# Layer norms placed beside the neighbouring stages, and RG-LRU's scan and row products split into stretches

## The edit

- Norms: the mean and the mean square both come from matmuls with a matrix of 1/1024, the first of them straight from the bf16 copy of `h`. VectorE subtracts the mean (from PSUM) and multiplies by the reciprocal root; GpSimd has no part any more. ScalarE writes gain times value plus bias into `hb`; `h` itself keeps the value without gain and bias, and the next stage's residual additions apply `ALPHA` times gain, and `ALPHA` times bias.
- Tiles 0 to 2 of a norm run during the last units of the stage ahead, tiles 3 and 4 during the first units of the stage behind. The MLP takes its first ten and last ten units in another order (`MLP_ORDER`), and some weights are loaded earlier.
- RG-LRU: the row products and the scan run in five stretches, one per tile, each scan taking its start value from the last column of the stretch before; those of a block lie beside the next block's units. The convolution's first product moves from VectorE to ScalarE. The output projection of the first four blocks is spread over seven steps.
- The store has four staging buffers and three PSUM places; VectorE copies most tiles.

```diff
+MLP_ORDER = ([(0, 0), (0, 1), (0, 2), (1, 0), (1, 1), (0, 3), (0, 4), (1, 2), (1, 3), (1, 4)]
+             + [(f, t) for f in range(2, 6) for t in range(5)]
+             + [(6, 0), (6, 1), (6, 2), (7, 0), (7, 1), (6, 3), (7, 2), (6, 4), (7, 3), (7, 4)])
...
+        self.pe_ln(3, 3)
+        for k in range(4):
+            turn(k)
+        self.pe_ln(3, 4)
+        for k in range(4, 17):
+            turn(k)
...
+        self.act_ln_sums(3, 3)
+        self.act_ln_root(3, 3)
+        self.act_ln_sums(3, 4)
+        self.act_ln_out(3, 2)
+        self.act_ln_root(3, 4)
+        self.act_ln_out(3, 3)
+        self.act_ln_out(3, 4)
+        for k in (13, 15):
+            out(k)
...
+    def act_ln_sums(self, L, t):
         act, got, put = self.act, self.got, self.put
+        c0, w = WIDE[t]
+        act.wait_ge(*got(*self.ln_last(L, t)))
+        hv = self.h32[:, :, c0:c0 + w]
+        act.e.copy(out=self.hb[:, :, c0:c0 + w], in_=hv).then_inc(*put("ln_x", L, t))
+        if t:
+            act.wait_ge(*got("ln_p", L, t - 1))
+        elif L == 0:
+            act.wait_ge(*got("rg_y", 7, 4))
+        elif L == 2:
+            act.wait_ge(*got("gl_ds0", 10))
+        act.e.activation(out=self.l_sq[:, :, 0:w], in_=hv, func=AF.Square).then_inc(*put("ln_q", L, t))
+    def pe_ln(self, L, t):
         pe, got, put = self.pe, self.got, self.put
+        w = WIDE[t][1]
+        p1, p2 = self.ln_banks(L, t)
+        pe.wait_ge(*got("ln_x", L, t))
+        if L == 1 and t == 3:
+            pe.wait_ge(*got("ml_r", 39, 3))
+        elif L == 1 and t == 4:
+            pe.wait_ge(*got("ml_h", 39, 7))
+        elif t:
+            pe.wait_ge(*got("ln_d", L, t - 1))
+        elif L == 0:
+            pe.wait_ge(*got("rg_ue", 39))
+        elif L == 1:
+            pe.wait_ge(*got("ml_sadd", 31))
+        elif L == 2:
+            pe.wait_ge(*got("gl_fa", 59))
+            pe.wait_ge(*got("gl_gs", 59, 0))
+        else:
+            pe.wait_ge(*got("ln_d", 2, 4))
+        for c in range(8):
+            pe.e.matmul(p1, lhsT=self.onesb[:, :], rhs=self.hb[:, c, WIDE[t][0]:WIDE[t][0] + w], start=c == 0, stop=c == 7)
+        pe.wait_ge(*got("ln_q", L, t))
+        for c in range(8):
+            i = pe.e.matmul(p2, lhsT=self.onesb[:, :], rhs=self.l_sq[:, c, 0:w], start=c == 0, stop=c == 7)
+        i.then_inc(*put("ln_p", L, t))
+    def act_ln_root(self, L, t):
         act, got, put = self.act, self.got, self.put
+        w = WIDE[t][1]
+        rs = self.l_rs[t % 2][:, 0:w]
+        act.wait_ge(*got("ln_p", L, t))
+        if t:
+            act.wait_ge(*got("ln_v", L, t - 1))
+        elif L == 2:
             act.wait_ge(*got("gl_ds1", 11))
+        act.e.activation(out=self.l_tmp[:, 0:w], in_=self.ln_banks(L, t)[0], func=AF.Square).then_inc(*put("ln_t", L, t))
+        act.wait_ge(*got("ln_v", L, t))
+        act.e.activation(out=rs, in_=rs, func=AF.Ln, bias=LN_EPS).then_inc(*act.own())
+        act.wait_ge(*act.prev())
+        act.e.activation(out=rs, in_=rs, func=AF.Exp, scale=-0.5).then_inc(*put("ln_r", L, t))
+    def dve_ln_centre(self, L, t):
         dve, got, put = self.dve, self.got, self.put
+        c0, w = WIDE[t]
+        p1, p2 = self.ln_banks(L, t)
+        dve.wait_ge(*got("ln_t", L, t))
+        if L == 0 and t < 2:
+            dve.wait_ge(*got("rg_xrb", 39))
+        if t >= 2:
+            dve.wait_ge(*got("ln_z", L, t - 2))
+        dve.e.tensor_tensor(out=self.l_rs[t % 2][:, 0:w], in0=p2, in1=self.l_tmp[:, 0:w], op=ALU.subtract).then_inc(*put("ln_v", L, t))
+        hv = self.h32[:, :, c0:c0 + w]
+        dve.wait_ge(*got("ln_q", L, t))
+        dve.e.tensor_tensor(out=hv, in0=hv, in1=p1.unsqueeze(1).broadcast_to([128, 8, w]), op=ALU.subtract).then_inc(*put("ln_d", L, t))
+    def dve_ln_scale(self, L, t):
+        dve, got, put = self.dve, self.got, self.put
+        c0, w = WIDE[t]
+        hv = self.h32[:, :, c0:c0 + w]
+        dve.wait_ge(*got("ln_r", L, t))
+        dve.wait_ge(*got("ln_d", L, t))
+        dve.e.tensor_tensor(out=hv, in0=hv, in1=self.l_rs[t % 2][:, 0:w].unsqueeze(1).broadcast_to([128, 8, w]),
+                            op=ALU.mult).then_inc(*put("ln_z", L, t))
+    def act_ln_out(self, L, t):
+        act, got, put = self.act, self.got, self.put
+        c0, w = WIDE[t]
+        g, b = self.ln_cols(L)
+        act.wait_ge(*got("ln_z", L, t))
+        for c in range(8):
+            hc = self.h32[:, c, c0:c0 + w]
+            i = act.e.activation(out=hc if L == 3 else self.hb[:, c, c0:c0 + w], in_=hc, func=AF.Identity,
+                                 scale=self.pcol[:, PC["ln1g"] + g + c:PC["ln1g"] + g + c + 1],
+                                 bias=self.pcol[:, PC["ln1g"] + b + c:PC["ln1g"] + b + c + 1])
+        i.then_inc(*put("ln_h", L, t))
+    def ln_residual(self, L, c):
+        g, b = self.ln_cols(L)
+        return self.dc("ln", g + c), self.dc("ln", b + c)
...
+            gp.wait_ge(*got("rg_pg", 39))
+            self.gp_mlp_load1(0, 0)
+            self.gp_mlp_load2(0, 0)
+            gp.wait_ge(*got("rg_po", 1, 4, 7))
+            self.gp_mlp_load1(0, 1)
+            self.gp_mlp_load2(0, 1)
             self.gp_states_vm(0)
+        else:
+            gp.wait_ge(*got("gl_pw", 59, 7))
+            self.gp_mlp_load2(1, 1)
...
         up(0)
+        self.pe_ln(L, 3)
+        for x in range(40):
+            if x + 1 < 40:
                 up(x + 1)
+            if x == 1:
+                self.pe_ln(L, 4)
+            if x in (35, 36, 38):
+                self.pe_ln(L + 1, {35: 0, 36: 1, 38: 2}[x])
             down(x)
             if layer == 0:
+                for r in self.states_of(x):
+                    self.pe_states(r)
...
+        hidden(0)
+        self.act_ln_out(L, 2)
+        self.act_ln_root(L, 3)
+        hidden(1)
+        self.act_ln_sums(L, 4)
+        hidden(2)
+        self.act_ln_root(L, 4)
+        hidden(3)
+        self.act_ln_out(L, 3)
+        hidden(4)
+        self.act_ln_out(L, 4)
+        for x in range(5, 36):
+            hidden(x)
+        self.act_ln_sums(L + 1, 0)
+        hidden(36)
+        self.act_ln_root(L + 1, 0)
+        self.act_ln_sums(L + 1, 1)
+        hidden(37)
+        self.act_ln_out(L + 1, 0)
+        self.act_ln_root(L + 1, 1)
+        hidden(38)
+        self.act_ln_sums(L + 1, 2)
+        self.act_ln_out(L + 1, 1)
+        hidden(39)
+        self.act_ln_root(L + 1, 2)
...
+                if f == 0:
+                    i = dve.e.scalar_tensor_tensor(out=hv, in0=hv, scalar=gain, in1=po, op0=ALU.mult, op1=ALU.add)
                 else:
-                    dve.wait_ge(*got("ml_h", q - T, oc))
-                    tt(dve, hv, hv, po, ALU.add).then_inc(*put("ml_h", q, oc))
+                    dve.wait_ge(*got("ml_h", layer * 40 + MLP_AT[f - 1, t], oc))
+                    if f == 1:
+                        i = dve.e.scalar_tensor_tensor(out=hv, in0=po, scalar=bias, in1=hv, op0=ALU.add, op1=ALU.add)
+                    else:
+                        i = dve.e.tensor_tensor(out=hv, in0=hv, in1=po, op=ALU.add)
...
+        self.dve_ln_centre(L, 3)
+        add(0)
+        self.dve_ln_scale(L, 3)
+        self.dve_ln_centre(L, 4)
+        add(1)
+        self.dve_ln_scale(L, 4)
+        for x in range(2, 35):
+            add(x)
+        for x in range(35, 40):
+            if x in (35, 36, 38):
+                self.dve_ln_centre(L + 1, {35: 0, 36: 1, 38: 2}[x])
+            add(x)
+            if x in (35, 36, 38):
+                self.dve_ln_scale(L + 1, {35: 0, 36: 1, 38: 2}[x])
...
+        chunks = lambda s: [("out", g, s, i) for i in range(3 if s == 0 else 8)]
         self.r_out = {}
         for g in range(2):
-            for s in range(5):
-                step = 20 * g + 22 + (0 if s < 2 else s - 1)
-                chunks = [("out", g, s, i) for i in range(3 if s == 0 else 8)]
-                self.r_out.setdefault(step, []).extend(chunks)
-        ring = [c for step in sorted(self.r_out) for c in self.r_out[step]]
+            flow = [c for s in range(5) for c in chunks(s)]
+            if g == 0:
+                for i in range(7):
+                    self.r_out[22 + i] = flow[5 * i:5 * i + 5]
+            else:
+                for step, part in ((42, flow[0:11]), (43, flow[11:19]), (44, flow[19:27]), (45, flow[27:35])):
+                    self.r_out[step] = part
...
+    def rg_rows(self, n):
+        b, s = n // 5 - 1, n % 5
+        if not 0 <= b < 8:
+            return []
+        if b == 7:
+            return [(b, x) for x in range(5)] if s == 1 else []
+        return [(b, 0), (b, 1)] if s == 1 else [(b, s)] if s > 1 else []
...
+            if 4 <= n < 42:
+                b, s = divmod(n - 4, 5)
+                if s < 2:
+                    gproj(5 * b + s)
+                if s == 2:
+                    for x in (2, 3, 4):
+                        gproj(5 * b + x)
+            for b in self.rg_tails(n):
+                tails(b)
             out(n)
+            if 42 <= n < 45:
```

(188 more changed lines are left out.)

482 lines of the change are left out of this document (208 added, 274 removed).

## What the kernel has to compute

```python
def _trunk(...):                                  # DEPTH = 2
    for layer in range(DEPTH):
        mixed = even_mixer(h) if layer % 2 == 0 else odd_mixer(h)
        h = _layer_norm(ALPHA * h + mixed, ln1_g[layer], ln1_b[layer])
        h = _layer_norm(ALPHA * h + square(relu(h @ w1[layer])) @ w2[layer], ln2_g[layer], ln2_b[layer])

def _layer_norm(x, g, b):
    mu = mean(x, -1)
    var = mean(square(x - mu), -1)
    return (x - mu) * rsqrt(var + LN_EPS) * g + b
```

## Baseline

| | us |
|---|---|
| median of 3 runs | 3930.56 |
| lowest, highest | 3844.56, 3968.72 |
| the profiled execution | 3842.3 |
| its span on core 0, the slowest | 3840.7 |
| TensorE busy | 2747.7 (72%) |
| VectorE busy | 1961.3 (51%) |
| GpSimd busy | 1630.1 (42%) |
| ScalarE busy | 1447.8 (38%) |
| mean granted TensorE clock, cores 0 to 7 | 0.839 to 0.848 |

### Its profile

How to read it: one execution, slowest core, us unless ns; L and a number is a source line. 1 busy time by engine, 2 the same in 40 slices (tenths; PEclk the granted TensorE clock), 3 DMA queues, 4 the chain that set the end, 5 groups by cost and what they waited for, 6 DMA issues and landing times.

```text
span 3840.7 us, 49748 instructions; the slowest of 8 cores (3816.7 to 3840.7 us)
## 1 busy us (share of the span) xinstructions
PE 2747.7 (72%) x15392; PEld 1436.6 (37%) x15647; DVE 1961.3 (51%) x3085; ACT 1447.8 (38%) x2759; POOL 1630.1 (42%) x1588
## 2 busy tenths in 40 slices
PE   3676667644655499998188888677867654999982
PEld 3333333322222244443044444444444422444432
DVE  4477567655557344445445555454535463434441
ACT  3454454344243211112344443545454442111124
POOL 1233433344334544433644344455454556333344
PEclk8687788877878699998599989887778776999996
DMA  7100410212100334430332212222232102222102
GB/s 146 19 2 9 41 17 1 28 14 25 14 2 9 44 58 86 81 68 9 44 67 39 48 52 52 34 40 36 41 42 40 34 1 44 30 37 45 23 1 93
DMA packets 223289, 145.81 MB, mean 38 GB/s; under 512 B 107108, under 2 KB 202152, under 8 KB 223032
## 3 DMA queue, kind: packets, MB, share of 16 engines
q0 software_dynamic: 141008, 70.97, 16.0%
q1 hardware_dynamic: 82024, 71.63, 6.6%
HBM read 177.30 MB, written 36.24 MB: 56 GB/s over the span
## 4 chain that ended last, share of the span: by engine, by line
PE 47%; DVE 14%; POOL 13%; issue 12%; ACT 10%; DMA 3%; DVEq 0%; POOLq 0%; ACTq 0%; SPq 0%
PE ps L154 25%; POOL arenaF L162 3%; PE ps L2615 3%; PE ps L2750 3%; DVE arenaF L1787 2%; DVE arenaF L2247 2%; POOL arenaB L2505 2%; PE ps L2144 2%; PE ps L1357 2%; PE ps L2113 2%; POOL h L162 1%; PE ps L1523 1%; PE ps L2638 1%; PE ps L2730 1%; DMA arenaF<-xp 1%
## 5 line engine op out<-in xcount | busy, mean ns | idle before, releaser
L162 DVE TENSOR_TENSOR h<-h,ps 128x512 f32<-128x512 f32 (+1 forms) x560 | 337.2, 611 | 483.1 <-PE ps L154 480.4
L154 PE MATMUL ps<-hb,wbuf 128*128 128x512 bf16 (+1 forms) x2512 | 492.8, 351 | 100.2 <-DMA wbuf<-w 95.0
L154 PE MATMUL ps<-arenaB,wbuf 128*128 128x512 bf16 (+1 forms) x2512 | 482.7, 348 | 2.7 <-DVE h L162 0.2
L158 ACT ACTIVATE arenaF<-ps 128x512 f32<-128x512 f32 (+1 forms) x340 | 181.6, 534 | 785.3 <-PE ps L154 668.3
L162 POOL TENSOR_TENSOR arenaB<-arenaF 128x512 bf16<-128x512 f32 (+1 forms) x320 | 290.6, 916 | 429.1 <-ACT arenaF L158 417.4
L154 PEld LDWEIGHTS ps<-hb,wbuf 128*128 128x128 bf16 x2560 | 236.1, 99 | 345.8 <-issue 108.1
L154 PEld LDWEIGHTS ps<-arenaB,wbuf 128*128 128x128 bf16 x2560 | 233.0, 98 | 243.0 <-issue 0.3
L2750 PE MATMUL ps<-arenaB,wbuf 128*128 128x512 bf16 (+1 forms) x597 | 168.8, 398 | 49.1 <-DVE arenaB L3096 23.8
L3116 DVE TENSOR_TENSOR h<-h,ps 128x512 f32<-128x512 f32 (+2 forms) x245 | 157.8, 673 | 87.5 <-PE ps L2750 83.9
L154 PE MATMUL ps<-arenaB,onesb 128*128 128x512 bf16 (+1 forms) x314 | 92.5, 464 | 150.4 <-DVE arenaB L678 150.0
L162 POOL TENSOR_TENSOR arenaF<-arenaF 128x512 f32<-128x512 f32 (+1 forms) x40 | 125.6, 3139 | 160.7 <-ACT arenaF L158 160.7
(11 more groups left out here) (317 smaller groups left out, 5689.3 us busy)
## 6 DMA issues: line engine op xcount, KB each, us to landing
wbuf<-w POOLq DMA_DIRECT2D x32, 1024.0 KB, 15.1
wbuf<-w_in_o POOLq DMA_DIRECT2D x40, 256.0 KB, 8.2
wbuf<-w_in_e POOLq DMA_DIRECT2D x36, 256.0 KB, 5.9
arenaF<-xp SPq DMA_DIRECT2D x16, 512.0 KB, 6.8
arenaF<-st_ssd SPq DMA_DIRECT2D x32, 256.0 KB, 4.2
ssd_s<-arenaF SPq DMA_DIRECT2D x32, 256.0 KB, 3.2
arenaF<-st_gla SPq DMA_DIRECT2D x4, 2048.0 KB, 10.4
gla_s<-arenaF SPq DMA_DIRECT2D x4, 2048.0 KB, 13.1
```

What stands on the lines that cost most here:

```text
L154: return pe.e.matmul(out, lhsT=lhsT, rhs=rhs, start=start, stop=stop)
L158: return a.e.activation(out=out, in_=in_, func=func, **kw)
L162: return v.e.tensor_tensor(out=out, in0=a, in1=b, op=op)
```

## Expected

TensorE starving around the four norms (460 us) and convolutions stopped in RG-LRU were taken as the bound. 280 less 25 plus 40 us gives 295: 3547 us from the profiled execution, about 3635 from the median; predicted 3575, between 3460 and 3690.

## On the chip

Change in run time: -5.4%.

| | before | after |
|---|---|---|
| lowest run, us | 3838.35 | 3633.09 |
| median of 4 runs, us | 3887.56 | 3709.14 |
| profiled execution, us | 3842.3 | 3633.57 |
| its span on the slowest core, us | 3840.7 | 3632.0 |
| TensorE busy, us | 2747.7 | 2784.2 |

The change is faster: the ratio is 0.9458, 95% interval 0.9418 to 0.9499.

What follows compares the result with a forecast made beforehand.

Steps and rivals of the forecast that it cites:

- The forecast's other sum: Whole kernel: the 295 us gain taken from the median of 3930.56 us, giving about 3635 us.
- 25 us of new stalls: MLPs and odd mixer: wide ScalarE or VectorE pieces delay the emptying of PSUM, costing 25 us of the gain.
- claim that room is there: MLP between norms: TensorE busy 488.5 of 497 us, VectorE only 216 and ScalarE 91, so norm work fits beside it.
- its doubt about stalls: Norms beside neighbours: wide ScalarE or VectorE pieces of 4 to 6 us delay emptying PSUM, which cannot be hidden.
- the four stretches: Around the four layer norms: 460 us with TensorE starved, 35, 45, 35 and 65 us left, a gain of 280 us.
- the split of the scan and row products: RG-LRU: spread over units, with one convolution product moved to ScalarE, it gains 5 us per block, 40 us in all.
- The strongest way to the other side: Norms and RG-LRU: TensorE waits for each inserted piece in full, losing the 280 us; about 4010 us, slower 0.03.
- Its other part: RG-LRU: split scans lengthen each of 40 units by 2 us, while the weights still come late.

## Looking back

### Why the prediction was right in its direction and short in its size

The forecast was 3575 us, between 3460 and 3690 us, from a gain of 295 us; the kernel took 3633.1 us at its lowest, 209 us less than the 3842 us before. (The forecast's other sum, 3635 us, meets the measured time by luck: it takes the too large 295 us from the median of 3930.56.)

The main cause of the gain is the norms: with RG-LRU left as it was and the rest changed, the kernel took 3595.1 us against 3842 us before, 247 us less. The forecast had 255 us for them (280 us less 25 us of new stalls), so the sum of this term held. That it came so near is in part luck, for both of its parts were 80 to 86 us too small: by the stages' lengths on TensorE, the stretches around the norms became 360 us shorter, not 280, and the two MLPs 111 us longer, where 25 us of stalls were booked.

What the 247 us are made of:

- **The place beside the neighbours: 104 us.** With the new norms in one piece between the stages the kernel took 3737.3 us, against 3633.1 us with their tiles among the neighbours' units. The forecast's claim that room is there was right, and so was its doubt about stalls: the MLPs grew by 53.6 and 57.8 us. In part that is the norms' own matmuls, now inside them (16 to 17 us in each), in part TensorE waiting 1 to 4 us at a time for VectorE's or ScalarE's wide pieces, and 16.6 us once, at the start of the second MLP: 25 us of waits in the first MLP, 38 us in the second. The forecast expected 180 us of the four stretches to be left; by the same lengths about 100 us are, and the price is paid in the neighbours.
- **The norm itself, the earlier weights and the store: the other 143 us**, by subtraction. The forecast did not part this from the place. In the chain of waits before, 13.3, 20.6 and 12.1 us behind the first three norms were transfers of weights, 46 us, which now start earlier. Most of the remaining 97 us fits the shorter tile: 16.0 us instead of 20 to 22 us makes 64 to 96 us on 16 tiles of 512. The store has an unknown part in it: with the norms in one piece, the end of the kernel behind the second MLP took 100 us instead of 132, and there the norm and the store both changed. The old tile was long because VectorE and GpSimd held each other up (5.51 instead of 1.03 us, 10.90 instead of 2.29 us). How the 143 us divide was worked out from rows and not tried in a run.

The step that failed is RG-LRU: 40 us of gain were forecast for the split of the scan and row products, 5 us per block, and it cost 38 us. With RG-LRU's old form put back, the time from the first to the last block's gate projections fell from 385.4 to 348.1 us, and the kernel from 3633 to 3595 us. The forecast saw that VectorE scans for 4.72 us while the convolutions stand still, that it idles 3.42 us in an ordinary unit, and concluded that moving the one into the other pays. Both halves of that were wrong, and a third thing was left out of the sum.

First, the end of the block did not become shorter. The rows of the changed kernel, VectorE with one of ScalarE from the end of a block on, then an ordinary unit:

```profile
1097.90 0.60 ACT L2324 ACTIVATE arenaF<-ps 128x512 f32<-128x512 f32 x1 [3.32 <-PE ps L2220]
1104.58 0.48 DVE L2377 SCALAR_TENSOR_TENSOR arenaF<-arenaF 128x144 f32<-128x144 f32 x1 [7.23 <-ACT arenaF L2313]
...
1115.02 2.46 DVE L2367 SCALAR_TENSOR_TENSOR arenaF<-extraF,pcol_s,arenaF 128x512 f32<-128x512 f32 x3 [1.58 <-POOL extraF L2165]
1117.40 0.68 DVE L2386 TENSOR_TENSOR arenaF<-arenaF 128x512 f32<-128x512 f32 x1
1118.19 1.44 DVE L2400 TENSOR_TENSOR_SCAN arenaF<-arenaF 128x512 f32<-128x512 f32 x1
1119.73 0.69 DVE L2413 TENSOR_TENSOR arenaB<-arenaF 128x512 bf16<-128x512 f32 x1
1120.34 1.53 DVE L2377 SCALAR_TENSOR_TENSOR arenaF<-arenaF 128x512 f32<-128x512 f32 x1
1123.45 2.46 DVE L2367 SCALAR_TENSOR_TENSOR arenaF<-extraF,pcol_s,arenaF 128x512 f32<-128x512 f32 x3 [1.58 <-POOL extraF L2165]
```

VectorE, freed of most of the row work, now waits 7.23 us for ScalarE, which is held by the square root, three table loads and five gelus, and the gelus wait for the gate projection (3.32 us in the first line). From one convolution to the next the end of this block took 16.9 us before and takes 17.3 us now. Two chains of almost the same length ran side by side there, and the forecast looked at one of them. The gate projection cut to an eighth in the last three tiles of each block shows it: with the split the kernel fell from 3633.1 to 3588.4 us, with the old form it stayed (3595.1 and 3599.5 us).

Second, the idle 3.42 us of an ordinary unit were not free. They belong to a loop in which VectorE's convolution, GpSimd's cast, squares and copy of the last columns, and the next convolution follow one another, and the row work that was put in lengthens that loop: a unit went from 7.14 us to 8.44 us (1115.02 to 1123.45 above). Two or three units of a block are lengthened so; its others became 0.5 to 0.6 us shorter, so a block with its end lost only 2 to 4 us, some 15 us in all. With the row work issued at the block's end again (all blocks but the fifth), still in five stretches and with the first product still on ScalarE, an ordinary unit took 6.42 us and the kernel 3602.6 us. Taking away two waits that the split had brought in changed nothing (3629.7 us), since VectorE was then busy for all but 0.64 of 8.30 us.

Third, the larger part of the loss lies in three units, and the forecast had no term for them. The output projection of the first four blocks ran in four units; now it is spread over seven, and the last three of these, in the sixth block, take 22.7, 16.3 and 15.0 us, where they take 15.7, 10.2 and 7.1 us with RG-LRU's old form: 21 us of the 37. The second of them in the changed kernel, from its convolution to the next:

```profile
1044.02 2.46 DVE L2367 SCALAR_TENSOR_TENSOR arenaF<-extraF,pcol_s,arenaF 128x512 f32<-128x512 f32 x3 [2.57 <-ACT extraF L2291]
...
1050.80 1.27 DVE L2427 TENSOR_TENSOR h<-h,ps 128x512 f32<-128x512 f32 x2
1051.62 5.28 PE L2249 MATMUL ps<-arenaB,wbuf 128*128 128x512 bf16 x12 [7.08 <-DVE h L2427]
...
1058.90 0.78 ACT L2288 ACTIVATE arenaF<-ps,pcol_s 128x512 f32<-128x512 f32 x1 [12.97 <-PE ps L2208]
...
1060.33 2.46 DVE L2367 SCALAR_TENSOR_TENSOR arenaF<-extraF,pcol_s,arenaF 128x512 f32<-128x512 f32 x3 [2.63 <-ACT extraF L2291]
```

The output projection on TensorE waits 7.08 us for VectorE's residual additions (line 2427), which stand behind the convolution and the row work; the next unit's input product (line 2208) stands behind the output projection, and ScalarE waits 12.97 us for it. These units stayed as long (55 to 58 us for the three, against 54) with the row work of all other blocks back at the block's end. No run put the output projection's four steps back alone, so how much of the 21 us is due to it, and how much to the fifth block's rows beside it, stays open.

The strongest way to the other side, that TensorE waits for each inserted piece in full, happened in a few places and not in most: at the end of MLP 1 it is busy for 92 of 105 us. Its other part, that the split scans lengthen the units, did come, at 37 us for the whole RG-LRU part instead of the 80 us named.

### What to carry to other kernels

A hole in which an engine stands still is worth filling only when no second chain holds it open; look at the engine that ends the wait after the work has been moved, not at the one that is busy now. Idle time inside a loop of several engines is part of the loop, and work put into it lengthens the period even when the engine's busy share stays under one. Where a stage has one full engine and others half empty, small pieces of another stage fit beside it, at the price of short waits wherever a piece stands ahead of the instruction that frees a PSUM bank.

### What the runs showed of the hardware

- In this kernel VectorE and GpSimd lengthened each other's instructions when both worked at once: the product that gives RG-LRU's row took 0.69 us alone and 1.21 us beside GpSimd's squares, GpSimd's product of 512 columns 1.03 us alone and 5.51 us beside VectorE's wide one.
- The scan along the free dimension took 4.72 us for 2192 columns, 1.28 to 1.44 us for 512 and 0.46 us for the first 144, so five stretches cost 0.9 to 1.5 us more than one scan.
- The granted clock was lower where TensorE was emptier: 0.58 to 0.61, near the lower of its two levels (1.2 GHz, 0.50), in the three norms that stood alone before (TensorE busy for 20 to 31 us of 101 to 127); 0.88 to 0.92 at the same borders now; 1.00, the upper level (2.4 GHz), in the middle of an MLP.
